# A job order for each engine, the mixing bias on VectorE, and the last block in halves

## The diff under test

`order()` is split in two: `mixing(engine)` builds a list for each engine from that engine's own `FIRST`, `STEADY` and `LAST`, and `feeding()` builds the rest, common to all. The order within an engine is no longer that of the other engines.

The first part of the diff is cut to one of the repeated lists before and after:

```diff
-STEADY = [("STORE_H", -4), ("KV", 0), ("SC", -1, 0), ("SC", -1, 1), ("NORM_SGU", -2), ("STATS", 1), ("MIX", -2), ("LN_B", -1), ("MASK", -1, 0), ...
+STEADY = {
+    "PE": [("KV", 0), ("SC", -1, 0), ("SC", -1, 1), ("MIX", -2), ("Q", 0, 0), ("Q", 0, 1), ("SC", -1, 2), ("MIX", -1), ("OUT", -3), ("SC", 0, 0),
+            ("PV", -1), ("SC", 0, 1), ("SC", 0, 2), ("UVZ", 0), ("UVZ", 1), ("PV", 0), ("RB", 1), ("OUT", -2)],
+    "ACT": [("KV", 0), ("SC", -1, 0), ("SC", -1, 1), ("NORM_SGU", -2), ("SC", -1, 2), ("STATS", 1), ("SC", 0, 0), ("STORE_H", -4), ("NORM_SGU", -1),
+            ("SC", 0, 1), ("NORM_ATT", -1), ("SC", 0, 2), ("UVZ", 0), ("UVZ", 1), ("STORE_H", -3), ("NORM_ATT", 0)],
...
+    "SP": [("T", -2), ("LOAD_X", 4), ("T", -1), ("LOAD_X", 5)],
+}
```

Five of the eleven `CAST` jobs and both loads of up group 1 go into GpSimd's `FIRST`; `UP_ORDER` is the order in which the groups are loaded and scaled:

```diff
+UP_ORDER = [1, 2, 0, 3, 4]
+    "POOL": [..., ("DIAG", 1), ("CAST", 0), ("XT", 4), ("XT", 5),
+            ("CAST", 1), ("CAST", 2), ("STATS", 2), ("NORM_ATT", 0), ("LOAD_UP", 1, 0), ("NORM_ATT", 1), ("LOAD_UP", 1, 1), ("STATS", 3), ("XT", 6),
+            ("NORM_ATT", 2), ("XT", 7), ("CAST", 3), ("CAST", 4), ("NORM_ATT", 3), ...
```

The stores of `hmid` go from SyncE's queue to ScalarE's, and the bias from TensorE to VectorE:

```diff
+                elif name == "STORE_H":                        # scalar_program; taken out of sync_program
+                    q.wait_ge(h_added, n + 1)
+                    act.dma_start(h_d[n * 128:(n + 1) * 128, :], x_r[n % 8]).then_inc(h_stored[n % 8], 16)

                     for hh in range(8):                        # tensor_program, MIX
                         cs = slice(hh * 64, (hh + 1) * 64)
-                        pe.matmul(ps(b)[:, cs], wsT[:, hh, :], nn[:, cs], start=hh == 0, stop=False, skip_group_check=True)
-                    q.wait_ge(ind_in, 16)
-                    q.wait_ge(bias_hi, 1)
-                    q.wait_ge(bslo_in, 16)
-                    pe.matmul(ps(b), bs2x, ind16, start=False, stop=True, skip_group_check=True).then_inc(mix_made)
+                        mm = pe.matmul(ps(b)[:, cs], wsT[:, hh, :], nn[:, cs], start=True, stop=True)
+                    mm.then_inc(mix_made)

-                    dve.tensor_tensor(sgo, ps(bank[job]), gvu_r[n % 2][:, 512:1024], ALU.mult).then_inc(sgo_done)
+                    for hh in range(8):                        # vector_program, MIX
+                        cs = slice(hh * 64, (hh + 1) * 64)
+                        mul = dve.scalar_tensor_tensor(sgo[:, cs], ps(bank[job])[:, cs], bsT[:, hh:hh + 1],
+                                                       gvu_r[n % 2][:, 512 + hh * 64:576 + hh * 64], ALU.add, ALU.mult)
+                    mul.then_inc(sgo_done)
```

In feeding, GpSimd's `NORM_P` copies `hR` unscaled to `db` beside ScalarE's sum of squares, and the row scale moves into the Tanh (`scale=ss[:, 2, n:n + 1]` in the place of 0.5). The last window has its own order, and block 31 is done in halves of 512 columns, with its transpose on TensorE:

```diff
+LAST_BLOCKS = [("TD", 28), ("NORM_P", 29), ("DN", 30, 0), ("TD", 29), ("DN", 30, 1), ("NORM_P", 30), ("G", 28, 0), ("G", 28, 1), ("P3", 28),
+               ("SQ_OUT", 28), ("TD", 30), ("G", 29, 0), ("G", 29, 1), ("P3", 29), ("SQ_OUT", 29), ("FINAL", 28), ("DN", 31, 0), ("ADD", 0),
+               ("G", 30, 0), ("G", 30, 1), ("P3", 30), ("TURN_LAST", 0), ("FINAL", 29), ("SQ_OUT", 30), ("DN", 31, 1), ("ADD", 1), ("FINAL", 30),
+               ("P3", 31), ("TURN_LAST", 1), ("G", 31, 0), ("G", 31, 1), ("GATED", 31), ("SQ_OUT", 31), ("FINAL", 31)]
+                elif name == "TURN_LAST":                      # tensor_program; ScalarE copies the bank to dT
+                    half, b = job[1], bank[job]
+                    take(b, (last_turned, half + 1))
+                    q.wait_ge(db_done, NBLK + half)
+                    for c in range(4 * half, 4 * half + 4):
+                        mm = pe.transpose(ps(b).bitcast(BF16)[:, c * 128:(c + 1) * 128], db_x[:, c * 128:(c + 1) * 128], ident)
+                    mm.then_inc(last_made)
+                elif name == "GATED":                          # vector_program
+                    for half in range(2):
+                        hs = slice(half * 512, half * 512 + 512)
+                        q.wait_ge(tanh_done, n + 1 + half)
+                        dve.scalar_tensor_tensor(sg[:, hs], sg[:, hs], 1.0, ps(bank["P3", n] + half), ALU.add, ALU.mult).then_inc(s_done)
+                        q.wait_ge(s_done, n + 1 + half)
+                        dve.scalar_tensor_tensor(hR[:, hs], sg[:, hs], 0.5, hR[:, hs], ALU.mult, ALU.add).then_inc(r_done)
+                    q.wait_ge(r_done, n + 2)
+                    dve.tensor_tensor(last_f, hR, gfin_bc, ALU.mult).then_inc(f_done)
```

More of the change, by code:

```diff
@@ L66 @@
[L66 to L76, removed]
@@ L89, in keys_of, with mixing, feeding @@
     return [j for j in range(3) if n // SB == (n - 1 + j) // SB]
-def order():
+def mixing(engine):
+    jobs = [("SETUP",)]
+    own = set(FIRST[engine]) | set(LAST[engine]) | {("LOAD_X", n) for n in range(8)} | {(a, i) for a in ("STATS", "LOAD_XT") for i in range(4)}
+    jobs += FIRST[engine]
+    loads = [(gi, part) for gi in UP_ORDER for part in range(2)]
+    fill = [g for g in loads if ("LOAD_UP", *g) not in own]
+    casts = [("CAST", i) for i in range(NFC // 2) if ("CAST", i) not in own]
+    scales = [(*g, k) for g in loads for k in range(8)]
+    for i in range(NPAIR - 1):
+        for j in STEADY[engine]:
+            if j[0] == "LOAD_UP":
+                if i >= 4 and fill:
+                    jobs.append(("LOAD_UP", *fill.pop(0)))
+            elif j[0] == "CAST":
+                if i >= 4 and casts:
+                    jobs.append(casts.pop(0))
+            elif j[0] == "SCALE_UP":
+                if i >= 4 and scales and 80 - len(scales) < 72 - 8 * len(fill):
+                    jobs.append(("SCALE_UP", *scales.pop(0)))
+            else:
+                at = j[1] + (i if j[0] in OF_PAIRS else 2 * i)
+                if not (0 <= at < (NPAIR if j[0] in OF_PAIRS else NBLK)) or (j[0], at, *j[2:]) in own:
+                    continue
+                if j[0] in ("SC", "MASK") and j[2] not in keys_of(at):
+                    continue
+                jobs.append((j[0], at, *j[2:]))
+    if engine == "POOL":
+        while scales:
+            jobs.append(("SCALE_UP", *scales.pop(0)))
+    return jobs + LAST[engine]
+def feeding(begun):
     jobs, due, count = [], [], [0]
@@ L100, in put @@
         jobs.append(job)
[L101 to L104, removed]
+        if job[0] == "P3" and job[1] < NBLK - 4:
+            later(1, "SQ_OUT", job[1])
+            later(3, "FINAL", job[1])
     def flush():
@@ L116, in job @@
         count[0] += 1
[L118 to L141, removed]
     for w in range(NW):
-        for ci in range(sum(j[0] == "U" for j in LAST) if w == 0 else 0, NFC):
+        for ci in range(begun if w == 0 else 0, NFC):
             if ci == (10 if w == 0 else 4):
@@ L167, in order @@
         if w == NW - 1:
[L168 to L174, removed]
+            count[0] = 1 << 30
+            flush()
+            for j in LAST_BLOCKS:
+                put(*j)
+            break
+        todo = [("TD", u), ("DN", u + 2, 0), ("TURN", u + 6), ("DN", u + 2, 1), ("G", u, 0), ("G", u, 1), ("P3", u), ("TD", u + 1),
+                ("DN", u + 3, 0), ("TURN", u + 7), ("DN", u + 3, 1), ("G", u + 1, 0), ("G", u + 1, 1), ("P3", u + 1)]
+        todo = [j for j in todo if (w >= 1 or j[0] in ("DN", "TURN")) and j[1] < NBLK]
         for j in todo:
-            if j[0] == "G" and j != ("G", NBLK - 2, 0):
+            if j[0] == "G":
                 flush()
@@ L181, in order @@
             job(*j)
-            if j[0] == "TD" and j[1] % 2 == 0 and j[1] < NBLK - 2:
+            if j[0] == "TD" and j[1] % 2 == 0:
                 put("NORM_P", j[1] + 1)
-            if j == ("TD", NBLK - 3):
-                later(2, "NORM_P", NBLK - 2)
-                later(3, "NORM_P", NBLK - 1)
-    count[0] = 1 << 30
-    flush()
     return jobs
@@ L198, in banks_of @@
             at[j] = at[j[0], j[1], 0]
+        elif j == ("TURN_LAST", 1):
+            at[j] = at["TURN_LAST", 0] + 1
+        elif j == ("P3", NBLK - 1):
+            at[j] = at["G", NBLK - 2, 0]
         elif j[0] in TENSOR and not (j[0] == "T" and j[1] < BY_DMA):
@@ L387, in dT_of @@
         return dT_x if b in (NBLK - 3, NBLK - 1) else dT_r
-    jobs = order()
-    bank = banks_of(jobs)
+    ffn = feeding(sum(j[0] == "U" for j in LAST["PE"]))
+    jobs = {e: mixing(e) + ffn for e in ("PE", "ACT", "DVE", "POOL", "SP")}
+    bank = banks_of(jobs["PE"])
     nth, seen = {}, {}
-    for j in jobs:
+    for j in jobs["PE"]:
         seen[j[0]] = seen.get(j[0], 0) + 1
@@ L397, in last_score_on @@
     def last_score_on(i):
-        return max(nth[j] for j in jobs if j[0] == "SC" and (j[1] - 1 + j[2]) // 2 == i)
+        return max(nth[j] for j in jobs["PE"] if j[0] == "SC" and (j[1] - 1 + j[2]) // 2 == i)
     def score_block(k):
-        return [j for j in jobs if j[0] == "SC"][k - 1][1]
+        return [j for j in jobs["PE"] if j[0] == "SC"][k - 1][1]
     scores = seen["SC"]
@@ L478, in take @@
                 read_out[b] = list(reader)
-            for job in jobs:
+            for job in jobs["PE"]:
                 name = job[0]
@@ L623, in tensor_program @@
```

(134 more changed lines are left out.)

144 lines of the change are left out of this document (76 added, 68 removed), and 19 rows, old and new, of tables (FIRST, LAST).

## The program it belongs to

```python
h = x
z = rmsnorm(h, g_mix) @ w_in                     # q | k | v | zu | zv
attn_o = windowed_gqa(q, k, v, sink)             # band of +-128 tokens, ALiBi
u  = gelu(zu); vv = layernorm(gelu(zv), ln_g, ln_b)      # chunks of 128, 8 groups of 64
mixed = einsum('hts,bnshc->bnthc', w_s, vv) + b_s.T[None, None, :, :, None]
sgu_o = u * mixed
h = h + concat(rmsnorm(attn_o, g_a), rmsnorm(sgu_o, g_s)) @ w_out
c = rmsnorm(h, g_ffn)
gate, val = split(c @ w_up)                      # 2816 columns each
gate = dwconv3_centred(gate, conv_w, conv_b)
h = h + (gelu(gate) * val) @ w_down
pg = sigmoid(rmsnorm(h, g_ple) @ w_ple_gate)
h = h + (p @ w_ple_proj) * pg
return rmsnorm(h, g_final)
```

## Where the time went without the edit

| | before |
|---|---|
| median of 3 runs | 1552.75 us (1552.44 to 1553.17) |
| the profiled execution: its time, its span | 1550.8 us, 1548.5 us (the slowest core) |
| spans of the 8 cores | 1535.2 to 1548.5 us |
| TensorE, VectorE, ScalarE, GpSimd busy | 1473.8, 902.2, 711.6, 455.5 us |
| chain that ended last | TensorE 67%, DMA 8%, VectorE 8%, issue 7%, GpSimd 5%, ScalarE 4% |

### Profiler output for the unedited kernel

One profiled execution on the slowest core, in us unless ns is written; L12 is line 12 of the kernel. 1 busy time (PEld: TensorE's weight loads), 2 busy tenths in 40 slices (PEclk: granted clock), 3 DMA queues, 4 the chain that ended last, 5 costly groups with the idle time before them and its releaser, 6 DMA issues.

```text
span 1548.5 us, 32774 instructions; the slowest of 8 cores (1535.2 to 1548.5 us)
## 1 busy us (share of the span) xinstructions
PE 1473.8 (95%) x10920; PEld 979.0 (63%) x10920; DVE 902.2 (58%) x1740; ACT 711.6 (46%) x1303; POOL 455.5 (29%) x838
## 2 busy tenths in 40 slices
PE   4899898989989999999999999999999999999996
PEld 3545455555548667585766858677685766758572
DVE  3766566666757456474654637456474655647464
ACT  3655655656554334262443526344252533525242
POOL 5545686878651111011111101111010210100101
PEclk9999999999999999999999999999999999999998
DMA  9549999999579403223130322303122240312122
GB/s 192 96 98 189 177 182 173 202 175 191 116 175 294 104 15 100 62 53 85 36 106 17 97 62 59 101 14 106 36 78 62 59 106 15 99 35 52 34 46 69
DMA packets 143830, 153.70 MB, mean 99 GB/s; under 512 B 103808, under 2 KB 116256, under 8 KB 142848
## 3 DMA queue, kind: packets, MB, share of 16 engines
q1 hardware_dynamic: 125360, 112.49, 27.8%
q0 software_dynamic: 18304, 39.11, 15.9%
HBM read 127.77 MB, written 40.89 MB: 109 GB/s over the span
## 4 chain that ended last, share of the span: by engine, by line
PE 67%; DMA 8%; DVE 8%; issue 7%; POOL 5%; ACT 4%; DVEq 0%; POOLq 0%; ACTq 0%; SPq 0%
PE ps L628 20%; PE ps L619 16%; PE ps L615 15%; PE ps L637 7%; DMA hmid<-x 4%; PE ps L564 3%; PE ps L598 3%; DMA x<-x 2%; DVE t L906 2%; DVE hR L936 1%; DVE sg L933 1%; PE ps L524 1%; DMA wq<-w_q 1%; ACT sg L748 1%; DVE uT L921 1%
## 5 line engine op out<-in xcount | busy, mean ns | idle before, releaser
L615 PE MATMUL ps<-cT,upg 128*128 128x258 bf16 x2816 | 373.4, 273 | 2.6 <-DVE upv L788 2.6
L619 PE MATMUL ps<-cT,upv 128*128 128x256 bf16 x2816 | 364.1, 272 | 3.1 <-DVE uT L921 3.1
L628 PE MATMUL ps<-dn,uT 128*128 128x512 bf16 x1408 | 309.0, 379 | 0.0
L615 PEld LDWEIGHTS ps<-cT,upg 128*128 128x128 bf16 x2816 | 274.7, 98 | 45.9 <-issue 2.8
L619 PEld LDWEIGHTS ps<-cT,upv 128*128 128x128 bf16 x2816 | 272.6, 97 | 41.9 <-issue 6.6
L955 POOL TENSOR_SCALAR ss<-ss 128x1 f32<-128x1 f32 (+1 forms) x112 | 22.1, 197 | 940.7 <-ACT sg L752 395.5
L726 ACT ACTIVATE t<-ps,convp 128x256 f32<-128x256 f32 x352 | 197.1, 564 | 207.1 <-PE ps L615 198.3
L628 PEld LDWEIGHTS ps<-dn,uT 128*128 128x128 bf16 x1408 | 137.7, 98 | 162.7
L906 DVE SCALAR_TENSOR_TENSOR t<-ps,convp,t 128x256 f32<-128x256 f32 x352 | 169.6, 482 | 102.7 <-ACT t L726 101.7
L908 DVE SCALAR_TENSOR_TENSOR t<-ps,convp,t 128x256 f32<-128x256 f32 x352 | 170.3, 484 | 38.0 <-DVE t L906 1.4
L733 ACT ACTIVATE ge<-t 128x256 bf16<-128x256 f32 x352 | 144.8, 411 | 58.1 <-DVE t L908 55.1
(11 more groups left out here) (117 smaller groups left out, 1498.6 us busy)
## 6 DMA issues: line engine op xcount, KB each, us to landing
hmid<-x SPq DMA_DIRECT2D x32, 512.0 KB, 9.1
hA<-hmid SPq DMA_DIRECT2D x32, 512.0 KB, 4.5
hR<-hmid SPq DMA_DIRECT2D x32, 512.0 KB, 4.4
out<-hR SPq DMA_DIRECT2D x32, 512.0 KB, 2.9
x<-x SPq DMA_DIRECT2D x26, 512.0 KB, 7.0
xT<-xT POOLq DMA_DIRECT2D x12, 512.0 KB, 13.1
w_down<-w_down POOLq DMA_DIRECT2D x11, 512.0 KB, 8.0
upg<-w_up POOLq DMA_DIRECT2D x4, 1024.0 KB, 17.0
```

The costliest lines, as they stand in the source:

```text
L615: mm = pe.matmul(ps(b)[:, 0:PW + 2], up[gi, 0][:, k, o:o + 128], cT[:, k, LH - 1:LH + PW + 1], start=k == 0, stop=k == 7)
L619: mm = pe.matmul(ps(b + 1)[:, 0:PW], up[gi, 1][:, k, o:o + 128], cT[:, k, LH:LH + PW], start=k == 0, stop=k == 7)
L628: mm = pe.matmul(ps(b), uT[:, ci, ts], dn_row(ci)[:, half * 512:half * 512 + 512], start=ci == 0, stop=ci == NFC - 1)
```

## On the chip

The edit cost 2.8% of the run time.

The changed kernel is slower: ratio 1.0275 to the kernel before, 95% interval 1.0243 to 1.0307 (medians 1597.54 and 1552.85 us, ten runs each). That is 42.7 us of 1552.85. The forecast was 1532, and its range ended at 1546.

A forecast was written before the change was run, and what follows sets the result against it. The prediction took TensorE to bound the kernel. From 1552.75 us it subtracted 12 (bias products), 8 (idle time in mixing) and 1.5 (the end), about 1531; it predicted 1532 us, range 1518 to 1546.

The forecast's parts named there:

- The new orders and the thinner DMA load: Mixing, 80 to 500 us: separate engine orders and lower DMA share return about a quarter of TensorE's 32 idle us, 8 us.
- the first 80 us nothing: Before 80 us TensorE waits on loads that the change leaves in place; gain counted as 0.
- the way to the other side: Mixing: TensorE behind late VectorE or ScalarE jobs, casts delaying first rows; 12 us eaten, about 1560 us; slower: chance 0.07.
- All the 12 us of bias products come back: Mixing: removing 32 bias products of 380 ns from nearly full TensorE gains the full 12 us.
- VectorE has room: Mixing: VectorE, busy 270 of 420 us (64%), would be near 73% with the bias work.
- VectorE's price: Mixing: eight small operations take about 1.8 us, up to 1.2 us more per block, about 37 us in all.
- The end gains 1.5 us: After TensorE's stop: halves cut 12.4 us to about 8.5, less about 2.5 for transposing block 31; net 1.5 us.
- The delay before it: At the end: transposing block 31 on TensorE behind its last addition delays the last gate products by about 2.5 us.
- Nothing to win in feeding: Feeding: TensorE is busy 996.9 of 1000 us, so no gain is counted there.

## Looking back

### Why the prediction was wrong

The main cause of the slowdown is that five casts of the down weights and two up loads of 1 MB each, sent on GpSimd's DMA queue from 37 to 65 us, were still being moved at 85 us, when the first mixed rows had to be transposed by DMA. The transposes landed after 38.6 us instead of 3.2, and TensorE stood still for 32.8 us on the slowest core (22 to 33 on all). With the casts and loads sent late again the ratio fell from 1.0275 to 1.0129; with them kept early and the first six transposes done by TensorE it fell to 1.0070. Each took that wait away. In the kernel before, the early sends alone made the same wait, of 13.0 to 19.6 us on every core, and the ratio 1.0071. A second, smaller cost is the stores on ScalarE's queue: with the sends late, putting them back took the ratio from 1.0129 to 1.0054. What it costs in the changed kernel itself was not run; ScalarE waited 5 us longer for rows of `x` there than before.

Point by point, as the prediction had it:

- **The new orders and the thinner DMA load, with nearly half the casts sent earlier, should give back 8 us, and the first 80 us nothing, as their loads stay in place.** This is the step that failed. It took the casts sent earlier for relief alone, as a lower DMA share later on, and put what they do at their new place at nothing. But the transposes of blocks 0 and 1 are issued at 85 and 96 us, beside what was sent from 37 to 65 us, and TensorE soon has no other work until the first has landed. Instead of 8 us given back, 29.3 us were lost before the first output projection. Casts delaying the first blocks' rows were named, as a part of the way to the other side, but without a price of their own: that way ended at 1560 us, 37 below what was measured.
- **How the transposes suffer.** A transpose is 1,056 packets of about 250 bytes (core 0 of the kernel before, one transpose in 85 to 95 us), 66 for each of 16 engines; the packets of its queue took 51 ns each on the mean before the change, and 272 ns beside the backlog, whose own took 365 ns. The Trainium skill, "DMA: Bandwidth & Descriptors", section "Queues, rings and completion order", says that each DMA engine goes round robin between its queues packet by packet. The trace agrees in that both queues moved side by side, but does not show them one for one: from 90 to 126 us the transposes' queue moved 1,870 packets, 117 for each engine, and the backlog's 959, 60 for each. Why a packet takes five times as long there stays open. That the amount matters is shown: with the five casts alone early, the first transpose landed in 9 to 14 us by core in place of 31 to 41, and the ratio was 1.0106.
- **All the 12 us of bias products come back, since VectorE has room.** The first half is a term sized too large. The 12.2 us are 32 times 380 ns, but products overlap on TensorE: the next one started 0.22 us after a bias product, and the mixing job took 0.46 us with it and 0.23 without (core 3). That makes about 7 us in 32 blocks, an estimate from these rows, and with the bias alone moved TensorE's busy time fell by 3.7 us. VectorE's price was near (eight operations of 273 ns for one of 686, 1.5 us more per block before their overlap, 30 us in all by the busy times, 37 forecast). The second half is wrong: room on the average is not room on the chain. In the kernel before, this part alone made it slower, 1.0088 (1.0042 to 1.0133), as TensorE's waits for VectorE grew from 13.5 to 20.6 us a core: for masked scores 9.2 times in place of 3.2, for normalised rows 8.1 times in place of 2.5. In the new orders, with the sends late, the ratio was 1.0129 with the bias on VectorE and 1.0172 with it on TensorE; the intervals overlap, and in the profiled executions the stretch from the first output projection to `U` was 2.3 us shorter with it on TensorE, so neither a gain nor a loss is shown there.
- **The orders of their own give back part of those 8 us.** They came with the stores on ScalarE's queue, which the sum held for nothing. A store there goes out only after ScalarE's own work (6.6 us after the block's addition on the mean, in place of 0.7); the load of `x` into the same buffer waits for it; and ScalarE itself then waits for `x`: from 130 to 440 us 14.3 us a core before, 19.5 in the changed kernel, and 31.7 with the sends late again. That the casts, which then share that stretch, make the last step is argued and not shown alone. With the sends late and the stores back on SyncE's queue that wait was 10.4 us and the ratio 1.0054 in place of 1.0129. In that kernel mixing ended 1.4 us sooner than before the change on the mean of the cores, which is all that orders and bias are seen to give.
- **The end gains 1.5 us.** The tail after TensorE's last product fell as forecast, 12.4 to 8.7 us (8.5 forecast). The delay before it was sized 2.5 us and measured 4.9: TensorE waited 1.8 us for GpSimd's copy of the last half and 0.8 for ScalarE's, and the sixteen gate products that followed took 5.30 us, not 3.61, at a granted clock of 0.76. From the last product of `U` to the end it takes 0.9 us more than before (49.8 and 48.9, means of 8 cores).
- **Nothing to win in feeding.** There was something to lose: from `U` to the end it takes 3.1 us more, about 2 of it from TensorE's waits for VectorE's `uT` (3.0 us in 14 waits before, 5.1 to 5.4 after, from 540 to 1500 us). With the bias alone moved they stay at 3.2 us, so it is not the bias; which of the other moved operations does it was not tried.

The stages add up on the mean of the cores: 29.3 us to the first output projection, 7.1 from there to `U`, 3.1 to the end, 39.5 in all; the slowest core's ratio says 42.7. With the sends late and the stores back (1.0054, interval from 1.0011), 2.8 us more than before lie between the first product of `U` and the end, and none in mixing. What stays open is how orders and bias share the 1.4 us won there, as the orders were never run alone; it is near what the runs can resolve.

### What to carry to other kernels

Before bulk loads are moved to an earlier place, look at how long they take to drain and at which short transfer the critical engine will wait for in that time: here a DMA transpose, made of many small packets, took 40 us beside the draining queue in place of 3. A store that frees a buffer should not sit in the queue of an engine that will wait for that buffer's next load. And the busy share of an engine says nothing on whether its longer operation lies on a chain: VectorE, 64% busy, took 30 us more work, and the kernel with that change alone was slower. Count what a removed product is worth by the distance to the next one's start, and not by its listed length.

### What the runs showed of the hardware

- Packets of a queue with DMA transposes took 51 ns each on the mean without a backlog and 272 ns beside a bulk queue whose packets took 365 ns; a transpose of 1,056 packets landed in 3.1 us alone and in 30.5 to 40.6 us beside it.
- The transposes slow the bulk as well: the last of the early sends landed at 113.9 to 131.7 us by core with two transposes among them, and at 98.9 to 108.2 us with the transposes on TensorE. From 85 to 126 us (core 0, with the transposes) the queues together moved 3.39 MB, 83 GB/s.
- A product of 512 columns is listed with 380 ns, but the next one started 0.22 us after it, and sixteen in a row took 3.61 us.
- The granted clock of TensorE fell with the idle time: 0.52 of 2.4 GHz, near its lower level of 1.2 GHz, in the 32.8 us in which it stood, and 0.76 over the last gate products, which cost 1.7 us there.
- A VectorE operation of 64 columns with a per-partition scalar, from PSUM, took 273 ns as listed, where 256 columns of the same kind took 482; eight in a row took 1.62 us (51.8 us in 32 blocks).
